# A decoder layer's start: x laid out by partition and taken two tiles at a time, and the first two key units multiplied together tile by tile

## The chip, the cores and the metric

The kernel runs on all 8 cores of one Trainium2 chip. Each core computes 64 of the 512 rows of the output. The metric is device microseconds of the slowest core. Three runs of the kernel before took 326.86, 327.17 and 327.19 us, median 327.17.

## The reference, cut to what matters

One decoder layer (DEPTH is 1) on x of 512 tokens by 1024 features, in float32. What the change touches is the first product, `x @ w_in`, of which the keys of all tokens are the first part that a core computes:

```python
def reference(x, mem, w_in, ...):
    for l in range(DEPTH):
        h = x @ w_in[l]
        fq, fk, fv, ff, dq, dk, dv, cq, ck, cv = jnp.split(h, split_points, axis=-1)
        fox_out = fox_attention(heads(fq, FOX_HEADS), heads(fk, FOX_HEADS), heads(fv, FOX_HEADS), ff, b_f[l])
        diff_out = diff_attention(dq.reshape(...), dk.reshape(...), heads(dv, DIFF_HEADS), diff_slopes, lam, ...)
        dil_out = dilated_mixture_attention(heads(cq, DIL_HEADS), heads(ck, DIL_HEADS), heads(cv, DIL_HEADS), dil_slopes)
        mix = jnp.concatenate([fox_out, diff_out, dil_out], axis=2).reshape(B, S, MIX_W) @ w_o[l]
        x = layer_norm(ALPHA * x + mix, ln1_g[l], ln1_b[l])
        x = layer_norm(ALPHA * x + memory_cross_attention(x, mem, ...), ln2_g[l], ln2_b[l])
        x = layer_norm(ALPHA * x + conv_glu_ffn(x, ...), ln3_g[l], ln3_b[l])
    return x
```

## The kernel before

Weights arrive as a stream of 512 KB units (`stream`, one strip of 128 x 1024 floats each) into a ring of 13 slots. The first units are four strips of keys (units 0 to 3), then four of values, then eight of queries. x arrives as `x_window`, the transposed x with the tokens of the core last, in 8 tiles of 128 features by 512 tokens, 256 KB each, into `x_raw`.

A product is made exact to nearly float32 by splitting both operands. ScalarE rounds a strip or a tile to the matmul's own format (`w_hi`, `x_hi`), VectorE or GpSimd subtracts the rounded from the raw (`w_lo`, `x_lo`), and TensorE (PE) adds three matmuls: high by high, high by low, low by high. So a key unit takes 8 tiles x 3 = 24 matmuls of 128x512, which sum in one PSUM bank: bank 0 for unit 0, bank 1 for unit 1, and so on. Units 2 and 3 have one matmul more per tile, for the forget gates (`gate_w`, L650).

There is no scheduler: each engine's instructions stand in the order in which they are written, and semaphores join the engines. Around the change the order is this.

- SyncE (SP) issues the loads: the first half of unit 0, tile 0 of x, the second half of unit 0, tiles 1 to 7, both halves of unit 1, then unit 2, the parameters (`cols`), units 3 and 4, the tables and so on. All go through one queue.
- ScalarE (L1162, L1166, L1170) rounds these pieces in the order in which they are issued, VectorE (L1465, L1470, L1475) subtracts in the same order. Then ScalarE rounds whole units (L1142).
- `low_by_vector` says who subtracts a whole unit: GpSimd (L614) for units 2 to 7, VectorE (L1457) later. GpSimd makes two bias rows between its units (L631, L633), which need the tables.
- PE runs 9 short matmuls on the identity matrix (L701), then unit 0 tile by tile, each tile waiting for its `x_lo`, then unit 1, 2 and 3 (all L675), then the values (L693).
- After its own pieces VectorE makes the gate weights (L1489, L1491, L1493) from `cols`.

When PE has ended a key unit, ScalarE and VectorE take the keys out of PSUM (L1148, L1508) and the unit's place in `w_hi` and `w_lo` is free for the unit four later.

Of the kernel before, what the change touches and what calls it, by code (L numbers as in the profile page):

```python
# [22 lines left out]
F32 = mybir.dt.float32  # L23
F32R = mybir.dt.float32r
ALU = mybir.AluOpType
ACT = mybir.ActivationFunctionType
# [3 lines left out]
P = 128  # L30
SEQ = 512
D = 1024
# [13 lines left out]
Q0 = SEQ - NQ  # L46
# [31 lines left out]

GROUPS = FT // 2
DOWN_LAG = 3  # L80
WARM_START, WARM_NORMS = 9, (5, 9)
UNITS = [("k", n) for n in range(4)] + [("v", n) for n in range(4)] + [("q", n) for n in range(KT)]
UNITS += [("v", n) for n in range(4, 8)] + [("k", n) for n in range(4, 8)]
# [67 lines left out]
def low_by_vector(n):  # L151

    if n < N_EARLY:
        return n < 2 or n >= VALUES_END[0]
    return True

# [125 lines left out]
def build_layer(nc, stream, x_window, x_query, mem_rows, mem_cols, params, tables, last_norm, gate_sums, out):  # L283
# [5 lines left out]
    def sem(name):  # L289
        return ctx.enter_context(nc.semaphore(name))  # L290

    with ctx:
# [112 lines left out]
        first_half_loaded = [sem(f"first_half_loaded{n}") for n in range(2)]  # L405
        first_half_hi = [sem(f"first_half_hi{n}") for n in range(2)]
        first_half_lo = [sem(f"first_half_lo{n}") for n in range(2)]
        x_loaded = [sem(f"x_loaded{k}") for k in range(KT)]
        cols_loaded = sem("cols_loaded")
        tables_loaded = sem("tables_loaded")  # L410
        xq_loaded = sem("xq_loaded")
# [142 lines left out]
        @block.sync  # L554
        def _(sp):
            def load(u):

                b = BEFORE[u]
                if b == -1:
                    sp.wait_ge(split_used, N_EARLY)  # L560
                elif b == -2:
                    sp.wait_ge(memo_done, 2 * KT)
                elif b in SPLIT_OF:
                    parts_wait(sp, SPLIT_OF[b])
                elif b is not None:
                    sp.wait_ge(direct_used, DIRECT_OF[b] + 1)
                sp.dma_start(slot(u), stream[u]).then_inc(slot_loaded[SLOT[u]], 16)

            half = STRIP // 2  # L570

            def load_first_half(u):
                sp.dma_start(slot(u)[:, 0:half], stream[u, :, 0:half]).then_inc(first_half_loaded[u], 16)

            def load_second_half(u):
                sp.dma_start(slot(u)[:, half:], stream[u, :, half:]).then_inc(slot_loaded[SLOT[u]], 16)

            def load_tokens(k):
                sp.dma_start(x_raw[:, k, :], x_window[k]).then_inc(x_loaded[k], 16)

            load_first_half(0)
            load_tokens(0)
            load_second_half(0)
            for k in range(1, KT):
                load_tokens(k)
            load_first_half(1)
            load_second_half(1)
            load(2)
            sp.dma_start(cols[:, :], params).then_inc(cols_loaded, 16)
# [12 lines left out]
        def _(pool):  # L602
# [29 lines left out]
                pool.wait_ge(bias_scaled, s + 1)  # L632
                pool.tensor_tensor(dst, dst, tab[:, 1, :], ALU.add).then_inc(bias_made, 1)  # L633

            for n in range(2, VALUES_END[0]):
                split_low(n)
                if n < 4:
                    make_bias(n - 2)
            make_bias(2)
            make_bias(3)  # L640
            pool.wait_ge(ident_made, 1)
# [2 lines left out]
        def _(pe):  # L644
# [10 lines left out]
            def key_value_unit(n, half, between=None):  # L655
# [5 lines left out]
                if kind == "k":  # L661
# [2 lines left out]

                        pe.wait_ge([v_evac_act, v_evac_vec][bank % 2], 2 + bank // 2 + 1)
                    for k in range(4 * half, 4 * half + 4):
                        if n <= 1 and k == 0:
                            pe.wait_ge(first_half_lo[n], 1)
                        if n <= 1 and k == KT // 2:
                            parts_wait(pe, n)  # L670
                        if n == 0:
                            pe.wait_ge(x_lo_done, k + 1)
                        rows = slice(k * P, (k + 1) * P)
                        for t, (w, x) in enumerate([(hi, x_hi), (hi, x_lo), (lo, x_hi)]):
                            mm = pe.matmul(ps[:, bank, :], w[:, rows], x[:, k, :], start=(k == 0 and t == 0),  # L675
                                           stop=(k == KT - 1 and t == 2))
                        if n in (2, 3):
                            forget_logits(n - 2, k)
# [26 lines left out]
                key_value_unit(n, 1)  # L705

            pe.wait_ge(ident_made, 1)
            warm_up(WARM_START)

            for n in range(4):
                whole_unit(n)

            whole_unit(4)
# [413 lines left out]
        def _(act):  # L1129
# [35 lines left out]
                act.wait_ge(slot_loaded[SLOT[n]], 16)  # L1165
                act.activation(part(True, n)[:, half:], slot(n)[:, half:], ACT.Copy).then_inc(part_hi, 1)  # L1166

            def round_tokens(k):
                act.wait_ge(x_loaded[k], 16)
                act.activation(x_hi[:, k, :], x_raw[:, k, :], ACT.Copy).then_inc(x_hi_done, 1)  # L1170

            round_first_half(0)
            round_tokens(0)
            round_second_half(0)
            for k in range(1, KT):
                round_tokens(k)
            round_first_half(1)
            round_second_half(1)
            for n in range(2, PARTS):
                round_strip(n)  # L1180
            act.wait_ge(lam_summed, 2)
# [253 lines left out]
        def _(vec):  # L1435
# [34 lines left out]
                vec.tensor_tensor(part(False, n)[:, half:], slot(n)[:, half:], part(True, n)[:, half:].bitcast(F32),  # L1470
                                  ALU.subtract).then_inc(part_lo_vec, 1)

            def low_tokens(k):
                vec.wait_ge(x_hi_done, k + 1)
                vec.tensor_tensor(x_lo[:, k, :], x_raw[:, k, :], x_hi[:, k, :].bitcast(F32), ALU.subtract)\  # L1475
                    .then_inc(x_lo_done, 1)

            low_first_half(0)
            low_tokens(0)
            low_second_half(0)  # L1480
            for k in range(1, KT):
                low_tokens(k)
            low_first_half(1)
            low_second_half(1)

            vec.wait_ge(cols_loaded, 16)
# [4 lines left out]
            vec.wait_ge(gate_w_split, 2)  # L1492
            vec.tensor_tensor(gate_w[:, :, GATE_LO:], given, gate_w[:, :, 0:FOX].bitcast(F32), ALU.subtract)\  # L1493
               .then_inc(gate_w_split, 1)
            w = HD // 2
            for n in range(2):
                a = COL_LAM + 2 * n * w
# [372 lines left out]
def build_program(nc):  # L1870
    def given(name, shape):
        return nc.dram_tensor(name, shape, F32, kind="ExternalInput").ap()

    stream = given("stream", [N_UNITS, P, STRIP])
    x_window = given("x_window", [KT, P, SEQ])
    x_query = given("x_query", [NQ, D])
    mem_rows = given("mem_rows", [P, MT, D])
    mem_cols = given("mem_cols", [P, KT, MEM])
    params = given("params", [P, N_COLS])
    tables = given("tables", [NQ, 3, SEQ])  # L1880
    last_norm = given("last_norm", [P, 2, D // 2])
    gate_sums = nc.dram_tensor("gate_sums", [FOX, SEQ], F32, kind="Internal").ap()
    out = nc.dram_tensor("out", [OWN, D], F32, kind="ExternalOutput").ap()
    build_layer(nc, stream, x_window, x_query, mem_rows, mem_cols, params, tables, last_norm, gate_sums, out)
# [106 lines left out]
```

## Time and profile before

| | us |
|---|---|
| median of 3 runs | 327.17 |
| the profiled execution | 327.32 |
| its span on the slowest core (core 6) | 325.4 |
| spans of the 8 cores | 323.1 to 325.4 |
| PE busy on core 6 | 307.8 (95%) |
| VectorE, ScalarE, GpSimd busy | 205.6, 171.8, 24.0 |
| granted clock, mean of a core | 0.986 to 0.996 |

The execution's time is 1.9 us above the span, which runs from the first to the last instruction of the slowest core. Engines in the rows: PE is TensorE's matmul, PEld its weight load, DVE is VectorE, ACT ScalarE, POOL GpSimd, SPq SyncE's issue of loads.
### The profile page before, as it was taken

To read this page: it belongs to the slowest core of one execution; us is meant where nothing else is said; L and a number is where in the kernel's file an instruction comes from. 1 tells how busy PE (TensorE), PEld (TensorE's weight loads), DVE (VectorE), ACT (ScalarE), POOL (GpSimd) and SP (SyncE) were. 2 spreads that over 40 slices of the span, in tenths; PEclk is the share of its full clock that TensorE was granted. 3 is DMA by queue.
4 is the path that set the end of the run, shared out by engine and by line. 5 is a ranking of instruction groups with operands and counts; after the bars stand their busy time and mean duration, and the time that the engine had idled before them with its cause. 6 is when DMAs were issued, how large, how long until landed. Compare 5 with 4: busy or idle time off the path is not lost.

```text
span 325.4 us, 4770 instructions; the slowest of 8 cores (323.1 to 325.4 us)
## 1 busy us (share of the span) xinstructions
PE 307.8 (95%) x1725; PEld 211.1 (65%) x1725; DVE 205.6 (63%) x422; ACT 171.8 (53%) x311; POOL 24.0 (7%) x21
## 2 busy tenths in 40 slices
PE   6799999999998999998999999899898999999991
PEld 5587788666776877665369999776565555555530
DVE  2751144596959468796014447778799998886243
ACT  3743122585456245560125557574499977776350
POOL 0039812300000000000000000000000000000000
PEclk9599999999999999999999999999999999999998
DMA  6999976298100032377999970999999999999401
GB/s 168 321 279 365 326 266 197 68 285 293 66 0 0 2 129 67 129 251 234 311 333 328 350 265 1 323 306 333 335 333 354 303 331 335 345 341 313 183 1 32
DMA packets 21157, 74.89 MB, mean 230 GB/s; under 512 B 2373, under 2 KB 2501, under 8 KB 20813
## 3 DMA queue, kind: packets, MB, share of 16 engines
q1 hardware_dynamic: 20538, 71.30, 66.9%
q10 hardware_dynamic: 597, 3.30, 3.3%
q8 instruction: 13, 0.21, 0.3%
q14 instruction: 9, 0.07, 0.1%
HBM read 74.32 MB, written 0.27 MB: 229 GB/s over the span
## 4 chain that ended last, share of the span: by engine, by line
PE 83%; DVE 6%; ACT 4%; issue 3%; DMA 2%; SPq 0%; ACTq 0%; DVEq 0%
PE ps L1067 15%; PE ps L675 15%; PE ps L693 12%; PE ps L736 10%; PE ps L1096 6%; PE ps L939 4%; PE ps L867 4%; PE ps L999 3%; PE ps L774 2%; PE ps L950 2%; DMA x_raw<-x_window 2%; PE ps L983 2%; DVE w_lo L1457 2%; PE ps L814 2%; PE ps L789 1%
## 5 line engine op out<-in xcount | busy, mean ns | idle before, releaser
L1142 ACT ACTIVATE w_hi<-ring 128x1024 fp32r<-128x1024 f32 x51 | 53.5, 1061 | 33.8 <-PE ps L675 12.7
L1457 DVE TENSOR_TENSOR w_lo<-ring,w_hi 128x1024 fp32r<-128x1024 f32 x45 | 54.3, 1230 | 10.7 <-ACT w_hi L1142 9.7
L675 PE MATMUL ps<-x_hi,w_hi 128*128 128x512 f32 x64 | 27.1, 424 | 4.6 <-DVE x_lo L1475 3.5
L675 PE MATMUL ps<-x_hi,w_lo 128*128 128x512 f32 x64 | 26.0, 406 | 0.0
L675 PE MATMUL ps<-x_lo,w_hi 128*128 128x512 f32 x64 | 26.0, 406 | 0.0
L693 PE MATMUL ps<-w_hi,x_hi 128*128 128x512 f32 x64 | 25.9, 404 | 0.0
L693 PE MATMUL ps<-w_hi,x_lo 128*128 128x512 f32 x64 | 25.0, 391 | 0.0
L693 PE MATMUL ps<-w_lo,x_hi 128*128 128x512 f32 x64 | 25.0, 390 | 0.0
L1219 ACT ACTIVATE prob_rows<-prob_rows,neg_max 66x512 f32<-66x512 f32 x20 | 14.3, 717 | 13.7 <-DVE neg_max L1579 13.7
L1508 DVE TENSOR_TENSOR k_lo<-ps,k_hi 128x512 fp32r<-128x512 f32 x8 | 5.5, 691 | 25.3 <-ACT k_hi L1148 25.3
L1391 ACT ACTIVATE bias_rows<-ps,cols 128x64 f32<-128x64 f32 x44 | 15.0, 403 | 11.3 <-PE ps L1076 11.3
L675 PEld LDWEIGHTS ps<-x_hi,w_hi 128*128 128x128 f32 x64 | 12.7, 198 | 10.3 <-DVE x_lo L1475 3.6
L1067 PE MATMUL ps<-w_hi,in_hi 128*66 128x512 f32 x44 | 17.8, 404 | 0.4 <-ACT in_hi L1287 0.4
L1579 DVE CUSTOM_DVE_ANT_0 prob_rows<-ps,bias_rows 66x512 f32<-66x512 f32 x20 | 13.0, 684 | 7.5 <-issue 7.1
L1067 PE MATMUL ps<-w_hi,in_lo 128*66 128x512 f32 x44 | 17.3, 393 | 0.0
L1067 PE MATMUL ps<-w_lo,in_hi 128*66 128x512 f32 x44 | 17.3, 392 | 0.0
L614 POOL TENSOR_TENSOR w_lo<-ring,w_hi 128x1024 fp32r<-128x1024 f32 x6 | 14.3, 2398 | 18.1 <-ACT w_hi L1142 18.1
L1809 DVE SCALAR_TENSOR_TENSOR bias_rows<-ps,cols,bias_rows 128x64 f32<-128x64 f32 x44 | 10.3, 277 | 8.1 <-ACT bias_rows L1391 8.1
L1457 DVE TENSOR_TENSOR w_lo_more<-ring,w_hi_more 128x1024 fp32r<-128x1024 f32 x11 | 13.4, 1220 | 2.9 <-ACT w_hi_more L1142 2.9
L693 PEld LDWEIGHTS ps<-w_hi,x_hi 128*128 128x128 f32 x64 | 12.0, 188 | 4.9 <-issue 2.5
L867 PE MATMUL ps<-ring,tab_rows 128*68 128x512 f32 x32 | 14.2, 593 | 0.5 <-DVE tab_rows L1698 0.5
L1457 DVE TENSOR_TENSOR w_lo_last<-ring,w_hi_last 128x1024 fp32r<-128x1024 f32 x11 | 13.4, 1220 | 2.0 <-ACT w_hi_last L1142 1.8
(246 smaller groups left out, 664.2 us busy)
## 6 DMA issues: line engine op xcount, KB each, us to landing
ring<-stream SPq DMA_DIRECT2D x97, 512.0 KB, 10.5
extra<-stream SPq DMA_DIRECT2D x19, 512.0 KB, 11.6
prob_rows<-stream SPq DMA_DIRECT2D x6, 512.0 KB, 11.4
forget_rows<-stream SPq DMA_DIRECT2D x6, 512.0 KB, 13.2
x_raw<-x_window SPq DMA_DIRECT2D x8, 256.0 KB, 7.9
ring<-stream SPq DMA_DIRECT2D x4, 256.0 KB, 7.2
mem_t<-mem_cols ACTq DMA_DIRECT2D x1, 1024.0 KB, 10.7
mem_tok<-mem_rows ACTq DMA_DIRECT2D x1, 1024.0 KB, 15.3
```

Source lines behind the costliest of these rows:

```text
L614: pool.tensor_tensor(part(False, n), slot(u), part(True, n).bitcast(F32), ALU.subtract).then_inc(part_lo_pool, 1)
L675: mm = pe.matmul(ps[:, bank, :], w[:, rows], x[:, k, :], start=(k == 0 and t == 0), stop=(k == KT - 1 and t == 2))
L693: mm = pe.matmul(ps[:, tok, :], x[:, 2 * q + k, ts], w[:, cs], start=(q == 0 and k == 0 and t == 0), stop=(q == 3 and k == 1 and t == 2))
L736: mm = pe.matmul(ps[0:width, banks[h], :], x[:, n, 0:width], w[:, cs], start=(n == 0 and t == 0 and fresh), stop=(n == KT - 1 and t == 2))
L867: mm = pe.matmul(ps[0:NX, MQ_BANKS[h], :], x1[:, n, :], slot(u)[:, 512 * h:512 * (h + 1)], start=(n == 0), stop=(n == KT - 1))
L939: mm = pe.matmul(ps[:, MEMQ_BANKS[j % 2], h * NQ:h * NQ + WIDE], slot(u)[:, c:c + P], act_flat[:, f * NQ:f * NQ + WIDE], start=(k == 0), s ...
L1067: mm = pe.matmul(ps[0:NQ, UP_BANKS[i % 2], :], x[:, k, 0:NQ], w[:, cs], start=(k == 0 and t == 0), stop=(k == KT - 1 and t == 2))
L1096: mm = pe.matmul(ps[OWN * h:OWN * (h + 1), DOWN_BANK, :], gated[:, i, :], slot(u)[:, 512 * h:512 * (h + 1)], start=False, stop=(i == FT - ...
L1142: act.activation(part(True, n), slot(u), ACT.Copy).then_inc(part_hi, 1)
L1219: act.activation(row, row, ACT.Exp, bias=neg_max[:, m:m + 1], scale=-1.0, accum_out=den[:, m:m + 1]).then_inc(exp_done, 1)
L1391: ins = act.activation(conv[:, i % 2, j, :], ps[:, UP_T_BANKS[g][i % 2], j % 2 * NQ + HALO:(j % 2 + 1) * NQ], ACT.Identity, bias=col(COL_C ...
L1457: vec.tensor_tensor(part(False, n), slot(u), part(True, n).bitcast(F32), ALU.subtract)\
```

## The change

- `x_window` is laid out as [128 partitions, 8 tiles, 512 tokens] instead of [8 tiles, 128, 512], so that several tiles can be loaded at once, in one row of each partition.
- x is loaded, rounded and subtracted in five groups of tiles: 0, then 1 and 2, then 3, then 4 and 5, then 6 and 7 (`X_GROUPS`).
- The order of the pieces on SP, ScalarE and VectorE is now: first half of unit 0, tile 0, first half of unit 1, tiles 1 and 2, tile 3, second half of unit 0, second half of unit 1, tiles 4 and 5, tiles 6 and 7.
- PE multiplies units 0 and 1 together: for each group the tiles of unit 0, then the same tiles of unit 1 (`first_keys`).
- Unit 2's remainder is subtracted by VectorE, behind the gate weights, instead of by GpSimd. GpSimd's first unit is unit 3, and its two bias rows stand behind units 3 and 4.

```diff
+X_GROUPS = [(0, 1), (1, 3), (3, 4), (4, 6), (6, 8)]
...
-        return n < 2 or n >= VALUES_END[0]
+        return n < 3 or n >= VALUES_END[0]
...
-            def load_tokens(k):
-                sp.dma_start(x_raw[:, k, :], x_window[k]).then_inc(x_loaded[k], 16)
+            def load_tokens(g):
+                ks = slice(*X_GROUPS[g])
+                sp.dma_start(x_raw[:, ks, :], x_window[:, ks, :]).then_inc(x_loaded[g], 16)
 
             load_first_half(0)
             load_tokens(0)
+            load_first_half(1)
+            load_tokens(1)
+            load_tokens(2)
             load_second_half(0)
-            for k in range(1, KT):
-                load_tokens(k)
-            load_first_half(1)
             load_second_half(1)
+            load_tokens(3)
+            load_tokens(4)
             load(2)
...
-            for n in range(2, VALUES_END[0]):
+            for n in range(3, VALUES_END[0]):
                 split_low(n)
-                if n < 4:
-                    make_bias(n - 2)
+                if n < 5:
+                    make_bias(n - 3)
...
+            def first_keys(n, k):
+
+                hi, lo = part(True, n), part(False, n)
+                rows = slice(k * P, (k + 1) * P)
+                for t, (w, x) in enumerate([(hi, x_hi), (hi, x_lo), (lo, x_hi)]):
+                    mm = pe.matmul(ps[:, n, :], w[:, rows], x[:, k, :], start=(k == 0 and t == 0),
+                                   stop=(k == KT - 1 and t == 2))
+                if k == KT - 1:
+                    mm.then_inc(split_used, 1)
+
             pe.wait_ge(ident_made, 1)
             warm_up(WARM_START)
-
-
-            for n in range(4):
+            for g, (k0, k1) in enumerate(X_GROUPS):
+                for n in range(2):
+                    for k in range(k0, k1):
+                        if k == 0:
+                            pe.wait_ge(first_half_lo[n], 1)
+                        elif k == KT // 2:
+                            parts_wait(pe, n)
+                        if n == 0 and k == k0:
+                            pe.wait_ge(x_lo_done, g + 1)
+                        first_keys(n, k)
+
+
+            for n in (2, 3):
                 whole_unit(n)
...
-            def round_tokens(k):
-                act.wait_ge(x_loaded[k], 16)
-                act.activation(x_hi[:, k, :], x_raw[:, k, :], ACT.Copy).then_inc(x_hi_done, 1)
+            def round_tokens(g):
+                ks = slice(*X_GROUPS[g])
+                act.wait_ge(x_loaded[g], 16)
+                act.activation(x_hi[:, ks, :], x_raw[:, ks, :], ACT.Copy).then_inc(x_hi_done, 1)
...
                .then_inc(gate_w_split, 1)
+            split_low(2)
             w = HD // 2
```

ScalarE's and VectorE's pieces are reordered as SP's are. PE at the start of unit 0, before, with what each matmul waits for (`x_lo_done`: a tile of x is split; `first_half_lo0`: the first half of unit 0):

```order
L675 MATMUL ps<-x_hi,w_hi 128x512 [waits x_lo_done,first_half_lo0]
L675 MATMUL ps<-x_lo,w_hi 128x512
L675 MATMUL ps<-x_hi,w_lo 128x512
L675 MATMUL ps<-x_hi,w_hi 128x512 [waits x_lo_done]
L675 MATMUL ps<-x_lo,w_hi 128x512
L675 MATMUL ps<-x_hi,w_lo 128x512
L675 MATMUL ps<-x_hi,w_hi 128x512 [waits x_lo_done]
```

PE at the same place in the changed kernel (`first_half_lo1`: the first half of unit 1):

```order
L711 MATMUL ps<-x_hi,w_hi 128x512 [waits x_lo_done,first_half_lo0]
L711 MATMUL ps<-x_lo,w_hi 128x512
L711 MATMUL ps<-x_hi,w_lo 128x512
L711 MATMUL ps<-x_hi,w_hi 128x512 [waits first_half_lo1]
L711 MATMUL ps<-x_lo,w_hi 128x512
L711 MATMUL ps<-x_hi,w_lo 128x512
L711 MATMUL ps<-x_hi,w_hi 128x512 [waits x_lo_done]
```

Before, three matmuls stand ahead of the second wait for x; now six do, the second three of them unit 1's, and the wait that follows is for two tiles. SP's loads at the start of the program, before:

```order
L573 DMA ring<-stream 128x512
L579 DMA x_raw<-x_window 128x512
L576 DMA ring<-stream 128x512
L579 DMA x_raw<-x_window 128x512 x7
L573 DMA ring<-stream 128x512
L576 DMA ring<-stream 128x512
L567 DMA ring<-stream 128x1024
```

And in the changed kernel (L574 is a first half, L577 a second half, L581 tiles of x):

```order
L574 DMA ring<-stream 128x512
L581 DMA x_raw<-x_window 128x512
L574 DMA ring<-stream 128x512
L581 DMA x_raw<-x_window 128x1024
L581 DMA x_raw<-x_window 128x512
L577 DMA ring<-stream 128x512 x2
L581 DMA x_raw<-x_window 128x1024 x2
L568 DMA ring<-stream 128x1024
```

Nine loads stand ahead of unit 2 where twelve stood, with the same bytes; unit 1's first half has moved from the eleventh place to the third.

## Rows read from the trace of the kernel before

**Rows 1.** The page, chain that ended last, share of the span by engine
```profile
PE 83%; DVE 6%; ACT 4%; issue 3%; DMA 2%; SPq 0%; ACTq 0%; DVEq 0%
```
**Rows 2.** Span and mean granted clock of the fastest and the slowest core
```profile
core 3: 323.1 us, clock 0.990
core 6: 325.4 us, clock 0.986
```
**Rows 3.** Chain of waits, core 6: start us, us, what
```profile
2.13 6.60 DMA x_raw<-x_window
...
8.75 0.64 ACT x_hi L1170
...
9.41 0.70 DVE x_lo L1475
...
10.16 13.83 PE ps L675 x48
...
38.17 10.93 PE ps L693 x48
```
**Rows 4.** Chain of waits, core 3
```profile
35.85 10.93 PE ps L693 x48
```
**Rows 5.** PE's timeline, core 6: start, us, what [idle before, releaser]
```profile
6.10 0.47 PE L675 MATMUL ps<-x_hi,w_hi 128*128 128x512 f32 x1 [0.37 <-DVE x_lo L1475]
...
10.76 0.63 PE L675 MATMUL ps<-x_lo,w_hi 128*128 128x512 f32 x1
11.18 0.63 PE L675 MATMUL ps<-x_hi,w_lo 128*128 128x512 f32 x1
...
16.10 0.39 PE L675 MATMUL ps<-x_hi,w_lo 128*128 128x512 f32 x1
16.33 0.40 PE L675 MATMUL ps<-x_hi,w_hi 128*128 128x512 f32 x1
...
23.15 0.39 PE L675 MATMUL ps<-x_hi,w_hi 128*128 128x512 f32 x1
```
**Rows 6.** Slices of core 6: from:to, us, busy per engine, PEclk, DMA share, GB/s
```profile
9.00:10.00 1.00, 0.00 (x0) 0.00 (x0) 0.72 (x2) 0.87 (x2) 0.00 (x0) 0.51 0.70 227
...
15.00:16.00 1.00, 1.00 (x4) 0.79 (x3) 1.00 (x2) 0.95 (x2) 0.00 (x0) 0.57 0.97 311
```
**Rows 7.** ScalarE's timeline, core 6
```profile
7.78 0.63 ACT L1166 ACTIVATE w_hi<-ring 128x512 fp32r<-128x512 f32 x1 [2.55 <-DMA ring<-stream]
...
9.51 0.63 ACT L1170 ACTIVATE x_hi<-x_raw 128x512 fp32r<-128x512 f32 x1
...
14.11 0.63 ACT L1170 ACTIVATE x_hi<-x_raw 128x512 fp32r<-128x512 f32 x1 [0.42 <-DMA x_raw<-x_window]
...
16.84 1.06 ACT L1142 ACTIVATE w_hi<-ring 128x1024 fp32r<-128x1024 f32 x1 [0.78 <-DMA ring<-stream]
```
**Rows 8.** ScalarE's timeline, core 2, tile 2 of x
```profile
9.85 0.63 ACT L1170 ACTIVATE x_hi<-x_raw 128x512 fp32r<-128x512 f32 x1 [0.28 <-DMA x_raw<-x_window]
```
**Rows 9.** Second half of unit 1, core 6: its issue, and us to landing
```profile
7.09 0.59 SPq L576 DMA_DIRECT2D ring<-stream  x1
...
ring<-stream SPq DMA_DIRECT2D x1, 256.0 KB, 8.3
```
**Rows 10.** The page, costliest groups: a whole unit's subtraction on VectorE
```profile
L1457 DVE TENSOR_TENSOR w_lo<-ring,w_hi 128x1024 fp32r<-128x1024 f32 x45 | 54.3, 1230 | 10.7 <-ACT w_hi L1142 9.7
```
**Rows 11.** Slices of core 2, columns as in rows 6
```profile
11.00:12.00 1.00, 1.00 (x4) 0.65 (x3) 0.81 (x2) 0.06 (x1) 0.00 (x0) 0.59 0.67 223
...
14.00:15.00 1.00, 1.00 (x4) 0.86 (x4) 1.00 (x2) 0.96 (x2) 0.00 (x0) 0.71 1.01 348
```
**Rows 12.** Timeline of core 6, GpSimd and VectorE
```profile
17.99 2.40 POOL L614 TENSOR_TENSOR w_lo<-ring,w_hi 128x1024 fp32r<-128x1024 f32 x1 [16.52 <-ACT w_hi L1142]
...
18.24 2.19 DVE L1491 CAST gate_w<-cols 128x32 fp32r<-128x32 f32 x1
```

More of the change, by code:

```diff
@@ L407, in build_layer @@
         first_half_lo = [sem(f"first_half_lo{n}") for n in range(2)]
-        x_loaded = [sem(f"x_loaded{k}") for k in range(KT)]
+        x_loaded = [sem(f"x_loaded{g}") for g in range(len(X_GROUPS))]
         cols_loaded = sem("cols_loaded")
@@ L666, in key_value_unit @@
                     for k in range(4 * half, 4 * half + 4):
[L667 to L672, printed above, removed]
                         rows = slice(k * P, (k + 1) * P)
@@ L1166, in round_second_half @@
                 act.activation(part(True, n)[:, half:], slot(n)[:, half:], ACT.Copy).then_inc(part_hi, 1)
-            def round_tokens(k):
-                act.wait_ge(x_loaded[k], 16)
-                act.activation(x_hi[:, k, :], x_raw[:, k, :], ACT.Copy).then_inc(x_hi_done, 1)
+            def round_tokens(g):
+                ks = slice(*X_GROUPS[g])
+                act.wait_ge(x_loaded[g], 16)
+                act.activation(x_hi[:, ks, :], x_raw[:, ks, :], ACT.Copy).then_inc(x_hi_done, 1)
             round_first_half(0)
             round_tokens(0)
+            round_first_half(1)
+            round_tokens(1)
+            round_tokens(2)
             round_second_half(0)
-            for k in range(1, KT):
-                round_tokens(k)
-            round_first_half(1)
             round_second_half(1)
+            round_tokens(3)
+            round_tokens(4)
             for n in range(2, PARTS):
@@ L1471, in low_second_half, with low_tokens @@
                                   ALU.subtract).then_inc(part_lo_vec, 1)
-            def low_tokens(k):
-                vec.wait_ge(x_hi_done, k + 1)
-                vec.tensor_tensor(x_lo[:, k, :], x_raw[:, k, :], x_hi[:, k, :].bitcast(F32), ALU.subtract)\
+            def low_tokens(g):
+                ks = slice(*X_GROUPS[g])
+                vec.wait_ge(x_hi_done, g + 1)
+                vec.tensor_tensor(x_lo[:, ks, :], x_raw[:, ks, :], x_hi[:, ks, :].bitcast(F32), ALU.subtract)\
                     .then_inc(x_lo_done, 1)
@@ L1479, in _ @@
             low_tokens(0)
+            low_first_half(1)
+            low_tokens(1)
+            low_tokens(2)
             low_second_half(0)
-            for k in range(1, KT):
-                low_tokens(k)
-            low_first_half(1)
             low_second_half(1)
+            low_tokens(3)
+            low_tokens(4)
             vec.wait_ge(cols_loaded, 16)
@@ L1874, in build_program @@
     stream = given("stream", [N_UNITS, P, STRIP])
-    x_window = given("x_window", [KT, P, SEQ])
+    x_window = given("x_window", [P, KT, SEQ])
     x_query = given("x_query", [NQ, D])
@@ L1981 @@
         end = (core + 1) * OWN
-        window = np.ascontiguousarray(np.concatenate([x_t[:, end:], x_t[:, :end]], axis=1)).reshape(KT, P, SEQ)
-        in_maps.append({**shared, "x_window": window,
-                        "x_query": np.ascontiguousarray(window.reshape(D, SEQ)[:, Q0:].T),
+        window = np.concatenate([x_t[:, end:], x_t[:, :end]], axis=1)
+        in_maps.append({**shared, "x_window": np.ascontiguousarray(window.reshape(KT, P, SEQ).transpose(1, 0, 2)),
+                        "x_query": np.ascontiguousarray(window[:, Q0:].T),
                         "params": lay_out_params(a, core), "tables": shape_tables(core)})
```

## The prediction

> **What bounds the kernel now.** I read the page first: TensorE (PE) is 83% of the chain that ended last [rows 1]. Then the list of cores: the slowest is core 6 with 325.4 us, the fastest core 3 with 323.1 [rows 2]. Then the chain of waits on both, for the place where they differ. Core 6 reaches the first values matmul (L693) at 38.17 us [rows 3], core 3 at 35.85 [rows 4]. 325.4 - 38.17 = 287.2 and 323.1 - 35.85 = 287.3: behind that point every core takes the same time, so the 2.3 us between them arise before it, and what the change does there passes into the end one for one. The slowest core decides, so the question is when the slowest core reaches it.
>
> On core 6 the stretch is as follows. Three matmuls run from 6.10 (unit 0, tile 0 of x), then PE waits. x tile 1 lands at 2.13 + 6.60 = 8.73, ScalarE rounds it in 0.64, VectorE subtracts in 0.70, and from 10.16 PE runs without a break [rows 3, 5]. Unit 2 starts at 23.15 [rows 5]; I call this moment T. From T to 38.17 are the 64 matmuls of units 2 and 3, 15.0 us, which the change leaves alone. Between 10.16 and T are 45 matmuls. At first they start 0.42 us apart (10.76, 11.18), at the end 0.23 apart (16.10, 16.33) [rows 5]: I use 0.427 and 0.2265. The granted clock explains it: 0.51 in the slice from 9 to 10 us, full again within 15 to 16, where the mean is 0.57 [rows 6]. If the level is 0.5 below and 1 above, the fall is at 9.0 and the rise at 15.86. So core 6 worked at 1.2 GHz for 5.7 us, about 13 matmuls, and lost 13 x 0.2 = 2.7 us. 45 x 0.2265 = 10.2, and 10.16 + 10.2 + 2.7 = 23.1, which agrees with T.
>
> **The change part by part.**
>
> *PE order.* The 48 matmuls stay 48. Before, 3 run with tile 0 and 45 need tile 1 and later. Now tile 0 gives 6 (3 of unit 0, 3 of unit 1 once its first half is there), and 42 wait for the pair of tiles 1 and 2. Moving three matmuls ahead of the wait saves 0.7 us at 2.4 GHz or 1.3 at 1.2.
>
> *Loads.* The bytes are the same and the order differs. I take the landing by bytes queued ahead: unit 1's first half now sits third, where the second half of unit 0 was rounded from 7.78 on [rows 7]. The pair lands when 1280 KB are in, where tile 2 did: it was rounded from 9.51 on core 6 and from 9.85 on core 2 [rows 7, 8]. The row length also changes, 2 KB to 4 KB for the pairs. From 8.73 to 7.09 + 8.3 = 15.39 ten loads of 256 KB in 2 KB rows landed, 0.67 us each; the next, 512 KB in 4 KB rows, was rounded from 16.84, so it landed at 16.82, 1.43 us later or 0.71 per 256 KB [rows 3, 7, 9]. So I take no gain for longer rows or for three fewer issues. Bounds: at best a pair lands with its first tile, 0.8 us earlier (8.73 for 9.5); at worst it is held as the third load was, for which ScalarE stood idle 2.55 us [rows 7].
> The Trainium skill (DMA: Bandwidth & Descriptors, section Bandwidth) says to batch DMAs to 1 MiB or more to get at least 75% of the peak rate. By that rule the pairs would land earlier, and the sum would be that of the second rival below; the two spacings just given do not bear it out here.
>
> *Two tiles at a time.* A 128x1024 rounding takes 1.06 us and a subtraction 1.23 [rows 7, 10], against 0.64 and 0.70 for one tile. From landing to matmul it is 0.02 + 1.06 + 0.03 + 1.22 + 0.05 = 2.4 us, against 8.73 to 10.16 = 1.4. So on core 6 the long run of matmuls starts at 9.5 + 2.4 = 11.9 instead of 10.16: 1.7 later, with 3 matmuls less to do. Later pairs are covered: 18 matmuls of tiles 1 to 3 take PE from 11.9 to at least 16.0; tiles 4 and 5 land where tile 7 did (14.1) [rows 7] and are ready at 16.5, so at most 0.5 us of waiting, and none at the low clock. The last pair lands at 15.39 and is ready at 17.8, ahead of its turn.
>
> *The clock, core 6.* PE now has a second burst of three matmuls at 7.76 + 1.4 = 9.2, and is otherwise idle to 11.9. Where the clock fell at 9.0 it had run three matmuls in the 3 us before, and it does the same now. With fall and rise as they were: 11.9 to 15.86 gives 4.0 / 0.427 = 9.3 matmuls, the other 32.7 take 7.4, and T = 23.3, against 23.15. The later start is nearly all paid by the three matmuls moved ahead and by the shorter work at the low clock.
>
> *The clock, core 2.* Here the level fell at 11.18 (0.59 in 11 to 12) and was back at 14.58 (0.71 in 14 to 15) [rows 11], a low stretch of 3.4 us, half as long as core 6's 6.8. In core 2 PE was at work through the whole stretch; in core 6 it stood idle for the first 1.1 us of it (9.0 to 10.16). After the change core 2 starts at 9.85 + 2.35 = 12.2, so it is idle 1.0 us after the fall, as core 6 was. With its short stretch: 2.4 / 0.427 = 5.6 matmuls low, 36.4 x 0.2265 = 8.2, T = 22.8. With a stretch as long as core 6's, to 18.0: 5.8 / 0.427 = 13.7, 28.3 x 0.2265 = 6.4, T = 24.4.
> Among eight cores the slowest is then between 23.3 and 24.4. I take the middle, 23.9, since whether some core draws the long stretch at a late start is chance: T + 0.75.
>
> *VectorE and GpSimd.* Unit 2's remainder moves to VectorE: 1.23 us behind the gate weights, which stood at 18.24 [rows 12]. The cast there took 2.19 us beside GpSimd's 2.40 us subtraction of unit 2 [rows 12], which is now gone from that time. VectorE is done near 20, and even with the slow cast near 22, ahead of 23.3. The wait of the key remainders queued behind it on VectorE is for matmuls that end at T. GpSimd starts with unit 3, needed 7.4 us after T, and has one strip less. Cost nothing, gain nothing, since PE did not wait for either.
>
> *Sum.* The profiled execution took 327.32 us, 1.9 above its span; + 0.75 gives 328.1. The median shown is 0.15 lower, so I forecast 328.0.
>
> **The rivals.**
> - *No change.* The short stretches stay short on the late cores. T is 23.3 at most, or pairs land a few tenths earlier: 327.2. For it: core 6 itself gives 23.3. Against it: it takes luck on all of eight cores.
> - *Faster.* Pairs come 0.8 us earlier, as by the best bound. Core 6 starts at 11.1: 4.8 / 0.427 = 11.1 matmuls low, 30.9 x 0.2265 = 7.0, T = 22.9; core 2 at 11.4 with the short stretch: 7.4 low, 34.6 x 0.2265 = 7.8, T = 22.4. If the clock did not fall at all, 11.9 + 9.5 + 0.5 = 21.9. Between these lies 22.3, or 326.3. Were PE free at each landing, T would be 15.39 + 2.4 + 12 x 0.2265 = 20.5, but 42 matmuls behind 11.9 exclude that.
> - *Much slower.* The slow start of the queue, in which the third load kept ScalarE waiting 2.55 us [rows 7], now holds the pair. If it lands at 12.0 on a late core, PE starts at 14.4 and 42 x 0.2265 = 9.5 give 23.9 with no low clock; with 5 to 10 matmuls at 1.2 GHz it is 24.9 to 25.9: about 329.3. It decides from a landing after 10.5 us. The Trainium skill (DMA: Bandwidth & Descriptors, section Latency and other measured facts) tells of slow copies where rows lie a large power of two apart in HBM; x's rows are now 16 KB apart, no load in the trace has that pitch, and it would act as this rival.
>
> **How the numbers follow.** Forecast 328.0 with its own range 327.6 to 328.8: 0.45. Much slower 0.08. No change 0.27. Faster 0.20. A measurement of this kernel tells 0.2% (0.65 us) from no change. Slower by more: 0.5, the forecast and the third rival less the forecast's lowest part, which lies within 0.65 us of before. Within: 0.3. Faster: 0.2. The range that leaves out 2 in 10 cuts half of the faster case and the end of the much slower one: 326.3 to 329.0.
>
> **What would show it.** On every core span minus the first L693 start should stay 287.2. The three matmuls of unit 1 should stand alone near 9.2, and the long run should start 2.4 us behind the landing of tiles 1 and 2, near 12. The granted clock should be 0.5 for a stretch of 3.4 or 6.8 us on the slow cores, and the long stretch should be found on late cores such as core 2. It is wrong if the pair lands before 9 us on the slow cores, if PE waits for unit 2's remainder, or if the clock stays full through the two short bursts.

## The result, and the profile after

The changed kernel takes 329.4 us (median of 20 runs, 328.23 to 330.64); the kernel before took 327.6 us on the same chips (median of 20). The ratio is 1.0049 with a 95% interval of 1.0035 to 1.0063: the change costs 1.6 us (the two medians themselves lie 1.8 apart; the ratio is the one used here). The forecast was 328.0 with a range to 329.0, so it had the sign and about half of the size, and the time lies outside the range. Of the 1.4 us between 328.0 and 329.4, 0.4 is the base: the forecast started from 327.17, and the kernel before took 327.6 in these 20 runs. The ratio leaves out executions that fell in a slower state of the chip, as the 354.5 and 358.4 us of the kernel before.

The page of the profiled execution after (328.85 us) says:

```profile
span 326.9 us, 4761 instructions; the slowest of 8 cores (324.9 to 326.9 us)
...
PE 84%; DVE 5%; ACT 4%; issue 3%; DMA 2%; SPq 0%; DVEq 0%; ACTq 0%
...
x_raw<-x_window SPq DMA_DIRECT2D x3, 512.0 KB, 8.9
```

The chain's shares stand as in [rows 1]; the shares of a whole program tell nothing here. The list of cores, the fastest and the two slowest:

```profile
core 0: 326.9 us, clock 0.985
core 1: 324.9 us, clock 0.994
...
core 7: 326.9 us, clock 0.977
```

Against [rows 2] the fastest core is 1.8 us later and the slowest 1.5. The chain of waits on core 7, which answers to [rows 3] (start us, us, what; L711 are the matmuls of units 0 and 1, L691 the values):

```profile
2.12 7.80 DMA x_raw<-x_window
...
9.94 1.07 ACT x_hi L1189
...
11.03 1.24 DVE x_lo L1497
...
12.31 12.61 PE ps L711 x42
...
39.79 10.93 PE ps L691 x48
```

326.9 - 39.79 = 287.1, as the 287.2 of before. All of the loss lies ahead of that point. The pair of tiles 1 and 2 lands at 9.92, is rounded in 1.07, subtracted in 1.24, and the long run of 42 matmuls starts at 12.31. Core 0 waits for the same pair, which lands later there, and its run of 42 matmuls is shorter, since fewer of them are slow:

```profile
2.12 8.40 DMA x_raw<-x_window
...
12.92 11.67 PE ps L711 x42
```

**What T is made of.** T is the start of unit 2, as in the prediction. For each core I counted on PE's timeline, from the first matmul on x to T, the steps from one start to the next: those of 0.33 to 0.65 us (a matmul at the slow pace, 0.2 us more than the fast 0.2265) and those above 0.65 us (PE waits). T is then, roughly, the start of the first matmul on x, plus the waits, plus 0.2 for each slow step, plus 48 fast steps of 0.2265. Means over the 8 cores of one profiled execution; the landing is issue plus time to landing in the row of the load with which 1280 KB are in (tile 2 before, the pair after). The third row is a second profiled execution of the changed kernel, from experiment 3:

| kernel | first matmul | landing | waits, sum | slow steps | T, mean | T, latest |
|---|---|---|---|---|---|---|
| before | 6.57 | 8.79 | 2.69 | 10.8 | 22.17 | 23.15 |
| after (328.85 us) | 6.64 | 9.86 | 4.33 | 10.6 | 23.88 | 24.77 |
| after, again (330.61 us) | 7.93 | 10.55 | 3.05 | 12.8 | 24.45 | 26.49 |

In the first execution T is 1.7 us later in the mean, 1.6 at the latest core, which is what the time lost. The slow steps are as many as before and the waits have grown by 1.64 us, nearly the whole loss. Before, the long run waited for tile 1, which landed at 8.05 in the mean; now it waits for the pair. That is 0.74 us for tile 2 (8.79 less 8.05), 1.07 for the pair's later landing, and 1.0 for its longer way to PE (2.4 us for 1.4), together 2.8, less what the three matmuls moved ahead give back (0.7 to 1.3 by the prediction's sum). The second execution divides otherwise: tile 0 of x was late too (6.40 for 5.05 in the mean), so the first matmul started 1.4 us later, and the waits grew by 0.4 only. So the split between waiting and a late start belongs to the single execution; that x lands late is in both.

### The profile page after: what moved, and what is told of

Read it like the earlier page. It is cut to its first block, busy times and chain, and to the rows that moved or that the text cites. A ratio compares the mean times of both kernels' runs of the same rounds, so it can differ in the third digit from the quotient of the medians.

```text
span 326.9 us, 4761 instructions; the slowest of 8 cores (324.9 to 326.9 us)
## 1 busy us (share of the span) xinstructions
PE 308.6 (94%) x1725; PEld 211.1 (65%) x1725; DVE 206.1 (63%) x420; ACT 170.8 (52%) x308; POOL 21.5 (7%) x20
## 4 chain that ended last, share of the span: by engine, by line
PE 84%; DVE 5%; ACT 4%; issue 3%; DMA 2%; SPq 0%; DVEq 0%; ACTq 0%
PE ps L1085 16%; PE ps L691 12%; PE ps L673 10%; PE ps L754 10%; PE ps L1114 6%; PE ps L957 4%; PE ps L885 4%; PE ps L711 4%; PE ps L1017 3%; DMA x_raw<-x_window 2%; PE ps L792 2%; PE ps L968 2%; PE ps L1001 2%; DVE w_lo L1478 2%; PE ps L832 2%
## 5 line engine op out<-in xcount | busy, mean ns | idle before, releaser
L1478 DVE TENSOR_TENSOR w_lo<-ring,w_hi 128x1024 fp32r<-128x1024 f32 x46 | 55.4, 1225 | 10.7 <-ACT w_hi L1160 9.8
L691 PE MATMUL ps<-w_hi,x_hi 128*128 128x512 f32 x64 | 25.9, 405 | 0.0
L691 PE MATMUL ps<-w_lo,x_hi 128*128 128x512 f32 x64 | 25.0, 390 | 0.0
L691 PE MATMUL ps<-w_hi,x_lo 128*128 128x512 f32 x64 | 25.0, 390 | 0.0
L673 PE MATMUL ps<-x_hi,w_hi 128*128 128x512 f32 x48 | 19.5, 407 | 1.1 <-ACT v_tok L1171 1.1
L673 PE MATMUL ps<-x_hi,w_lo 128*128 128x512 f32 x48 | 18.8, 392 | 0.0
L673 PE MATMUL ps<-x_lo,w_hi 128*128 128x512 f32 x48 | 18.8, 392 | 0.0
L691 PEld LDWEIGHTS ps<-w_hi,x_hi 128*128 128x128 f32 x64 | 12.0, 188 | 4.9 <-issue 2.5
L691 PEld LDWEIGHTS ps<-w_hi,x_lo 128*128 128x128 f32 x64 | 12.0, 188 | 2.6
L618 POOL TENSOR_TENSOR w_lo<-ring,w_hi 128x1024 fp32r<-128x1024 f32 x5 | 12.0, 2396 | 24.4 <-ACT w_hi L1160 24.4
## 6 DMA issues: line engine op xcount, KB each, us to landing
prob_rows<-stream SPq DMA_DIRECT2D x6, 512.0 KB, 11.4
mem_t<-mem_cols ACTq DMA_DIRECT2D x1, 1024.0 KB, 11.4
```

What stands on the lines that cost most here:

```text
L691: mm = pe.matmul(ps[:, tok, :], x[:, 2 * q + k, ts], w[:, cs], start=(q == 0 and k == 0 and t == 0), stop=(q == 3 and k == 1 and t == 2))
L1478: vec.tensor_tensor(part(False, n), slot(u), part(True, n).bitcast(F32), ALU.subtract)\
```

## Experiments

Every ratio is to the kernel before, from runs on the same chip, with its 95% interval. 0.001 is 0.33 us.

**1. The layout alone.** The kernel before with single tiles and its own order, only x_window laid out by partition, so that the rows of a tile lie 16 KB apart instead of 2 KB.

```diff
-                sp.dma_start(x_raw[:, k, :], x_window[k]).then_inc(x_loaded[k], 16)
+                sp.dma_start(x_raw[:, k, :], x_window[:, k, :]).then_inc(x_loaded[k], 16)
-    x_window = given("x_window", [KT, P, SEQ])
+    x_window = given("x_window", [P, KT, SEQ])
```

> The kernel before with the new layout of x_window alone ([128, 8, 512]); tiles still loaded one by one, 2 KB rows, now 16 KB apart. In the changed kernel the last piece ahead of unit 2 landed at 16.3 us (mean of 8 cores) against 15.2 before, and the pair of tiles 1 and 2 at 9.9 against 8.8. Theory P (the 16 KB pitch of the rows slows x's loads): the last of the twelve pieces lands near 16.3 and the time is 0.8 to 1.2 us above before. Theory L (a 512 KB load in 4 KB rows is held longer in the slow start of the queue, the layout is innocent): landing at 15.2, same time as before within 0.3 us.

Measured: 328.94 us, 1.0041 [1.0022, 1.0061]. The same kernel was run once more later, beside the padded ones:

> The 16 KB pitch with single tiles once more, on the same chip as the padded two: 1.0 to 1.6 us above before under both theories; if it is not, the first run was chance.

Measured: 329.48 us, 1.0059 [1.0042, 1.0077]. So the layout alone costs 1.3 to 1.9 us. Its chain of waits in the second run, slowest core (2):

```profile
2.12 9.84 DMA x_raw<-x_window
...
13.39 13.97 PE ps L675 x48
```

Tile 1 lands at 11.96 where it landed at 8.73 in [rows 3], and PE starts 3.2 us later. Over the cores tile 2 landed at 10.31 and 10.89 in the mean of the two runs, against 8.79, and T's mean is 23.62 and 24.18. Tile 0 is late as well, 5.97 and 6.57 against 5.05. The waits between matmuls hardly grew (2.73 and 2.87 against 2.69): the whole start moved.

**2. The same layout with another pitch.** Rows of 16 KB padded to 18 and to 20 KB; the loads read the same bytes in the same order.

```diff
-    x_window = given("x_window", [P, KT, SEQ])
+    x_window = given("x_window", [P, KT + 1, SEQ])
```

> The kernel before with the new layout for single tiles, rows padded to a pitch of 18 KB. Its 16 KB form was 1.35 us above before, with the last of twelve pieces at 16.0 us. Power of two: landing near 15.3, time within 0.3 us of before. Far apart: landing near 16, time 1 us or more above before.

> The same with a pitch of 20 KB. Power of two: as at 18 KB, within 0.3 us of before. Far apart: 1 us or more above.

Measured: 18 KB 327.24 us, 0.9986 [0.9976, 0.9995]; 20 KB 328.32 us, 1.0012 [1.0000, 1.0024]. The cost is gone, or nearly. The 18 KB kernel's chain of waits, core 1, the latest of its cores:

```profile
2.11 6.71 DMA x_raw<-x_window
...
10.25 14.19 PE ps L675 x48
```

Tile 1 lands at 8.82 here, near the 8.73 of [rows 3]. Tile 2's mean is 9.35 and 9.57, most of the way back. The last piece ahead of unit 2 is not back: 16.07 and 15.88, against 15.20 before and 16.00 in experiment 1. PE has work then, so I take it that only the early landings count.
The Trainium skill (DMA: Bandwidth & Descriptors, section Latency and other measured facts) gives rates that fall with the row pitch from 512 KiB up (207 GB/s there, 103 at 4 MiB), and says that a pad of a few KiB restores the rate. The pad works here too; but here 16 KB, a far smaller power of two, costs 1.3 to 1.9 us of a kernel's start, as these runs show.

The pad was also tried in the changed kernel itself:

> The changed kernel with x's rows padded from 16 KB to 18 KB apart in HBM. If a pitch that is a power of two is what slows x's loads, tiles 1 and 2 land near 9.0 as in the packed run, and the time is about 0.7 us above before. If it is that the rows are far apart at all (each load touches 2 MB of HBM instead of 256 or 512 KB), landing stays near 9.9 and the time 1.6 us above before.

Measured: 328.96 us, 1.0022 [0.9997, 1.0047], against the change's 1.0049 [1.0035, 1.0063]. The intervals overlap, so this run alone doesn't show a gain; it agrees with the packed one that follows.

**3. The change without the pitch.** The changed kernel, with each pair of tiles packed in an array of its own, so that its rows of 4 KB follow each other.

```diff
-                sp.dma_start(x_raw[:, ks, :], x_window[:, ks, :]).then_inc(x_loaded[g], 16)
+                src = x_window[{1: 0, 3: 1, 4: 2}[g]] if g in (1, 3, 4) else x_window[3][:, {0: 0, 2: SEQ}[g]:{0: SEQ, 2: 2 * SEQ}[g]]
+                sp.dma_start(x_raw[:, ks, :].rearrange("p k t -> p (k t)"), src).then_inc(x_loaded[g], 16)
...
-    x_window = given("x_window", [P, KT, SEQ])
+    x_window = given("x_window", [KT // 2, P, 2 * SEQ])
```

> The changed kernel with x packed so that the rows of a pair lie 4 KB apart, one behind the other (tiles 0 and 3: 2 KB rows 4 KB apart). All orders as changed. Theory P: tiles 1 and 2 land at 8.8 instead of 9.9, and the time falls by 0.8 to 1.0 us against the changed kernel, to about 0.8 us above before (my forecast's mechanism alone). Theory L: landing at 9.9 and 1.6 us above before, as the changed kernel.

Measured: 328.08 us, 1.0021 [1.0002, 1.0040], or 0.7 us. The pairs land at 9.00 in the mean, 0.86 earlier than in the changed kernel. The changed kernel was run once more beside experiments 1 and 2:

> The changed kernel on this chip, as the scale for the others: 1.2 to 2.0 us above before, the pair landing near 9.9 us and the last pair near 16.3.

Measured: 329.5 us, 1.0050 [1.0036, 1.0063]. So of the 1.6 us the pitch has about 0.9 and the rest of the change 0.7. By the two intervals the 0.9 is uncertain by about 0.8. The landings in single executions scatter too much to settle it: a kernel of experiment 8 with the old layout had tile 2 at 9.78 in the mean, in an execution of 328.53 us where its median is 326.66. The ratios carry the argument, and experiments 1 and 2 most of it.

**4. Only the pairs.** The order and the matmuls of before, x loaded, rounded and subtracted in the five groups, packed as in experiment 3.

```diff
+X_GROUPS = [(0, 1), (1, 3), (3, 4), (4, 6), (6, 8)]
...
-                act.activation(x_hi[:, k, :], x_raw[:, k, :], ACT.Copy).then_inc(x_hi_done, 1)
+                act.activation(x_hi[:, ks, :], x_raw[:, ks, :], ACT.Copy).then_inc(x_hi_done, 1)
...
-                            pe.wait_ge(x_lo_done, k + 1)
+                            pe.wait_ge(x_lo_done, [g for g, (a, b) in enumerate(X_GROUPS) if a <= k < b][0] + 1)
```

> The kernel before with x loaded, rounded and subtracted in the five groups of the change, rows of a pair packed 4 KB apart (so without the slow pitch), the order of the pieces and PE's order as before. If the pair alone delays the start, the long run of matmuls starts 1.5 to 1.8 us later (a landing 0.7 later and 1.0 more to split), with part of it taken up by the wait for unit 1's first half: 0.6 to 1.3 us above before. If interleaving is what costs in the packed run, this one is the same as before.

Measured: 329.07 us, 1.0046 [1.0028, 1.0064]. The pairs alone cost 1.5 us. Between this run and experiment 3 lie the interleaving of the two units, the new order and unit 2's move: 0.8 us back (1.0046 to 1.0021), in intervals that overlap. Waits 3.79, T's mean 24.06.

**5. Pairs loaded together, split one by one.** Experiment 3, with one rounding and one subtraction for each tile.

```diff
+                for k in range(*X_GROUPS[g]):
+                    act.activation(x_hi[:, k, :], x_raw[:, k, :], ACT.Copy).then_inc(x_hi_done, 1)
...
-                        if n == 0 and k == k0:
-                            pe.wait_ge(x_lo_done, g + 1)
+                        if n == 0:
+                            pe.wait_ge(x_lo_done, k + 1)
```

> The packed run (0.7 us above before) with the pairs still loaded together, but rounded and subtracted one tile at a time. The first tile of the pair is then ready 1.4 us behind the landing instead of 2.4. Theory (the later start is what costs, one for one or somewhat less): 0.5 to 1.0 us below the packed run, about as before. Rival (the late landing of the pair is all): as the packed run.

Measured: 327.14 us, 0.9984 [0.9964, 1.0004]: 1.2 us less than experiment 3, uncertain by about 0.9, for one edit. Its chain of waits, core 0:

```profile
1.64 5.97 DMA ring<-stream
...
9.05 13.48 PE ps L712 x45
```

PE starts its long run with unit 1's first half and does not stop for the pair at all. Waits 1.91, T's mean 21.74, against 3.27 and 23.14 in experiment 3.

**6. Single tiles in the new order.** All of the change's orders and unit 2 on VectorE, x in single tiles and in the old layout. It was timed twice, on two chips.

```diff
-X_GROUPS = [(0, 1), (1, 3), (3, 4), (4, 6), (6, 8)]
+X_GROUPS = [(k, k + 1) for k in range(KT)]
```

> The changed orders (first half of unit 1 third, units 0 and 1 multiplied together tile by tile, unit 2 subtracted by VectorE) with x in its old layout and one tile at a time. If what costs is the pair (its late landing, and 2.4 instead of 1.4 us from landing to matmul), the long run of matmuls starts where it did before (tile 1 lands third from 1024 KB, 8.2 us, start near 9.7) with three matmuls less to do: 0.5 to 1.0 us below before. If the interleaving itself costs (two short bursts, more low clock), it is 0.3 to 1 us above before.

> The single tiles in the old layout with the changed orders once more, in more rounds: 0.4 to 1.0 us below before, as the first time (0.9977). If that was chance, the interval holds 1.

Measured: 326.79 us, 0.9977 [0.9958, 0.9997], and 326.22 us, 0.9956 [0.9938, 0.9974]. Faster than both kernels, by 0.7 to 1.4 us against before and 2.4 to 3.0 against the change. Core 7 of the first run, chain of waits:

```profile
1.19 5.70 DMA x_raw<-x_window
...
8.41 13.91 PE ps L712 x48
```

Tile 0 is the last thing that this core waits for. T's mean is 21.49 and 20.84. In the second run the chain of the slowest core, 0, goes back to tile 4, which is the 24 matmuls before T:

```profile
4.50 9.45 DMA x_raw<-x_window
13.97 0.64 ACT x_hi L1190
14.63 0.70 DVE x_lo L1499
...
15.47 7.15 PE ps L712 x24
```

**7. Unit 2 on VectorE alone.** The kernel before with the change's edit of `low_by_vector`, of GpSimd's loop and `split_low(2)`, nothing else.

> The kernel before with nothing changed but unit 2's subtraction moved from GpSimd to VectorE (and GpSimd's bias rows one unit later). I costed it at nothing: same as before within 0.3 us. Rival: it takes away a hidden wait for GpSimd's subtraction of unit 3 on some cores, and is 0.3 us or more faster.

Measured: 327.96 us, 0.9998 [0.9967, 1.0028]. No cost and no gain shows, to within 1 us. The trace of the changed kernel is the finer witness: from T until 60 us PE's timeline has no idle time on any core, so it did not wait for unit 2's remainder or for GpSimd.

**8. The slow pace filled with other work.** Matmuls on the identity matrix behind tile 0 keep PE busy until the next tile comes: 12 calls of two matmuls each in the kernel before; 4 and 2 in the kernel of experiment 6; 5 and 10 in the changed one.

```diff
+                        if n == 0 and k == 1:
+                            warm_up(12)
```

> The kernel before with 12 more identity matmuls between tile 0 and tile 1 of unit 0, about 2.9 us at the full clock, in PE's idle time. If the low clock costs the slowest core 2.7 us of its 23.15, the matmuls keep their 0.23 us and the time falls by 1.0 to 1.5 us (less than 2.7 because PE then catches up with unit 1's first half, ready near 16). Rival: the clock falls all the same, and the time is the same or up to 0.5 us longer because the added matmuls stand in the way on cores where tile 1 comes early.

Measured: 327.52 us, 0.9998 [0.9972, 1.0024]. The slow steps fell from 10.8 to 2.4 of a core, worth 8.4 x 0.2 = 1.7 us, and the steps above 0.65 us, with the added matmuls in them, grew from 2.69 to 4.33 us. T's mean came 0.2 earlier. Two things took back what the pace gave. On cores 4 to 7 PE met a later wait, for tile 4 of x, in a step of 1.4 to 2.1 us. On cores 0 and 3 the added matmuls themselves ran slowly (24 in 4.0 us, where cores 4 and 5 took 2.8), and the long run started 2.9 and 2.5 us after tile 1 was ready. And on the two slowest cores, 4 and 5, something else stood behind. Core 5, chain of waits:

```profile
10.01 16.19 DMA tab_rows<-tables
...
26.28 0.62 POOL bias_rows L631
...
26.98 1.29 POOL bias_rows L633
28.27 2.35 POOL w_lo L614
```

GpSimd waits for the tables, makes the bias rows and only then subtracts unit 3. PE waits for it:

```profile
30.66 0.50 PE L677 MATMUL ps<-x_hi,w_hi 128*128 128x512 f32 x1 [1.19 <-POOL w_lo L614]
```

The same with unit 2 moved to VectorE, which takes GpSimd's first unit off that chain:

> The kernel before with the 12 identity matmuls of the last run and, besides, unit 2 subtracted by VectorE as in the changed kernel. In the last run the clock stayed high, yet on its slowest cores PE waited 1.2 us for GpSimd's subtraction of unit 3, which stood behind a bias row that waits for the tables. Theory: with unit 3 ahead of the bias rows that wait is gone and the saved clock shows: 0.7 to 1.3 us below before. Rival (the high clock is worth nothing because PE waits for the first half of unit 1 instead): same as before, as in the last run.

Measured: 328.06 us, 0.9981 [0.9948, 1.0014]. This decides nothing: the interval holds both no change and 1.7 us of gain. In the kernel of experiment 6:

> Single tiles in the old layout with the changed orders, which was 0.7 us below before, and identity matmuls in PE's two early gaps: 4 behind unit 0's tile 0 and 2 behind unit 1's. If the low clock is what still costs its slowest cores, they lose most of it: 1.5 to 2.3 us below before (the bound is then unit 2's remainder, ready near 20). If the loads bind, it stays at 0.5 to 0.8 us below.

Measured: 326.66 us, 0.9962 [0.9930, 0.9994], not to be told from experiment 6 itself. In the changed kernel:

> The changed kernel with identity matmuls in its two gaps, 5 and 10. The profile of it shows a low clock from 8.5 us on in its slowest core for 10 us. If the low clock is part of the loss, the time falls by 1 to 1.8 us against the changed kernel, to about before. If the late pair is all, it stays at 1.4 to 1.8 us above before.

Measured: 330.46 us, 1.0069 [1.0041, 1.0098]. Slow steps 3.2 instead of 10.6, and no gain. Core 6, PE's timeline, shows why:

```profile
9.39 0.77 PE L711 MATMUL ps<-x_hi,w_hi 128*128 128x512 f32 x1 [3.65 <-DVE x_lo L1499]
...
10.81 2.34 PE L699 MATMUL ps<-ident 128*128 128x128 f32 x10
...
14.14 2.39 PE L699 MATMUL ps<-ident 128*128 128x128 f32 x20
16.29 0.47 PE L711 MATMUL ps<-x_hi,w_hi 128*128 128x512 f32 x1
```

The first matmul on tile 0 started at 9.39 here, late, since its load landed at 7.86. So PE still had 10 and 20 added matmuls to do, from 10.81 to 12.79 and from 14.14 to 16.29. The pair had landed at 9.90, and PE came to it at 16.29. A filler of fixed length suits one arrival only.

## Why the prediction missed

**Held.** The pass-through: span minus the first values matmul is 287.0 to 287.5 on every core. The terms of the pair's way to PE: 0.02 + 1.07 + 0.02 + 1.24 + 0.04 = 2.4 us on core 7. Later pairs hidden on the slow cores: core 7 runs its 42 matmuls without a stop (core 1, the fastest, did wait for the second pair, 1.3 us where the prediction allowed 0.5). VectorE and GpSimd at nothing: PE's timeline after T, and experiment 7. That the pair's latency outweighs the three matmuls moved ahead: splitting two tiles in one piece was put at 1.0 us and measured at 1.2 (experiment 5). With packed pairs the whole costs 0.7 us, where 0.8 was forecast. That agreement is in part luck, since the clock step below failed too.

**Failed: the landing of the pair.** "The pair lands when 1280 KB are in, where tile 2 did", 9.5 and 9.85. It landed at 9.86 in the mean against 8.79 for tile 2, and at 10.53 and 10.56 on cores 0 and 4 against 9.80 and 9.82 on the two latest before. The step took the bytes and the row length into account and left the pitch of the rows at no price. Experiments 1 and 2 show that the pitch costs: alone 1.3 to 1.9 us in the kernel before, and a pad removes it. In the changed kernel packing takes 0.9 us off, uncertain by 0.8. It stood in the text as part of the rival *much slower*, at 0.08, priced by a landing at 12.0. The mechanism was that one, with about half the delay (1.07 us, where 12.0 for 9.85 makes 2.2), and the range ended below its 329.3. In the second execution it came whole: on core 7 tile 0 landed at 9.48 and the pair at 12.29, the long run started at 14.68, and T was 26.49. With no load of that pitch in the trace, the cost was an unknown, and an unknown widens the range; a chance of 0.08 took it for nearly excluded.

**A count in that step was wrong.** From 8.73 to 15.39 not ten loads of 256 KB landed but eight (tiles 2 to 7 and the two halves of unit 1). That is 0.83 us each, against 0.71 per 256 KB in the 4 KB rows. So the two spacings did point to a gain from longer rows, and the reason given for "no gain" falls. "No gain" was right all the same, by luck: with packed pairs in 4 KB rows (experiment 3) the 1792 KB between the pair and the last piece ahead of unit 2 took 6.4 us in the mean (9.0 to 15.4), and before, in 2 KB rows, also 6.4 (8.8 to 15.2).

**Failed: the low stretch on core 6.** "With fall and rise as they were" left 9.3 slow matmuls of the long run, T = 23.3. Core 6 is the clean test, since its pair landed at 9.65 and its run started at 12.05, both as forecast (9.5, 11.9). PE's timeline, core 6, after:

```profile
12.05 0.80 PE L711 MATMUL ps<-x_hi,w_hi 128*128 128x512 f32 x1 [3.61 <-DVE x_lo L1497]
12.64 0.63 PE L711 MATMUL ps<-x_lo,w_hi 128*128 128x512 f32 x1
...
18.19 0.41 PE L711 MATMUL ps<-x_hi,w_lo 128*128 128x512 f32 x1
18.43 0.40 PE L711 MATMUL ps<-x_hi,w_hi 128*128 128x512 f32 x1
```

The slow pace ended at 18.19, not at 15.86, after 14 steps, and T was 24.60. The granted clock of core 6 shows both edges (columns as in [rows 6]):

```profile
11.00:12.00 1.00, 0.00 (x0) 0.00 (x0) 1.00 (x2) 0.25 (x1) 0.00 (x0) 0.69 1.12 277
...
17.00:18.00 1.00, 1.00 (x4) 0.81 (x3) 0.65 (x2) 0.58 (x1) 0.00 (x0) 0.50 0.86 279
18.00:19.00 1.00, 1.00 (x5) 0.76 (x5) 0.84 (x1) 0.41 (x1) 0.00 (x0) 0.90 1.01 369
```

Worked out as in the prediction, 0.69 puts the fall at 11.4 and 0.90 the rise at 18.2. Before they stood at 9.0 and 15.86. So the stretch kept its length of 6.8 us and came 2.4 us later, together with the work. Unit 1's three matmuls had run ahead of it, from 7.47 (forecast near 9.2). Core 7 lies outside what the prediction allowed, a stretch of 3.4 or 6.8 us:

```profile
8.00:9.00 1.00, 0.59 (x2) 0.00 (x0) 0.65 (x1) 0.32 (x1) 0.00 (x0) 0.54 1.02 389
...
18.00:19.00 1.00, 1.00 (x5) 0.84 (x4) 0.92 (x5) 0.25 (x1) 0.00 (x0) 0.84 0.93 332
```

It was at 0.50 in between, so low from 8.1 to 18.3, and 16 of its steps were slow. Core 2 did show the long stretch that the prediction expected there, 6.8 us, but from 8.9 to 15.8 by its slices and not up to 18.0; it had 9 slow steps and T at 23.81.

So a late start was not paid back by a shorter slow stretch: 10.8 slow steps before, 10.6 after in the mean. The text hedged this with core 2's case (24.4) and took the middle, 23.9; the slowest of eight cores is not the middle of a core's two cases, it is the late end. How much each error weighs is not settled. In the first execution the two latest cores, 7 and 6, had their pairs at 9.92 and 9.65, near the forecast, and T at 24.77 and 24.60 by 16 slow steps each, while cores 0 and 4, with the late landings, had T at 24.43 and 24.34: there the slow stretch made the excess over 23.9. In the second execution every pair landed after 9.95, and late landings and up to 17 slow steps came together. The medians speak for the landing: with packed rows the time came out at the forecast.
The Trainium skill (TensorE: Matmul & The Clock Gate, section Part 1: The HAM clock gate) says that the number of slow matmuls at a start differs from run to run and is not to be fitted. The cores agree: 7 to 14 slow steps before, 6 to 16 after in the first execution and 6 to 17 in the second.

**The rivals.** *Faster* is excluded: neither pairing the loads nor the longer rows brought the pair earlier, packed or not (9.00 and 9.86 against 8.79). *No change* needed T at 23.3 at most on every core; six of eight were later, core 6 at 24.60.

**The parts, by these runs.** The interleaving of the units and the new order, with unit 2's move, are a gain of 0.7 to 1.4 us. Splitting the pairs in one piece costs 1.2 of it, the 16 KB pitch 0.9 more, loading them together between nothing and 0.9 (0.9984 against 0.9977 and 0.9956, intervals that overlap), and unit 2's move nothing that shows. These are steps between neighbouring runs, so their middles add up to the 1.6 us by themselves; each ratio is uncertain by about 0.002 (0.7 us), and each step by 0.8 to 0.9. Why the 16 KB pitch is slow at this point of the program no run tells beyond the pads: it stays open whether it is the memory's layout or the cores' reading at the same time.

## What to carry to other kernels

Where an engine waits for the first operand, the piece should be as small as the chain of load, rounding and subtraction allows: here two tiles in one saved three issues and cost 1.2 us in the splitting alone. A new layout of an input is a change of its own, with its own run, before it is joined with what it is meant to make possible; of this change the order was worth keeping and the layout and the pairs ate it. A part whose cost no row shows belongs in the range at its full size. And one execution's trace tells where a core waited, not how a loss divides: a second trace of the same kernel divided it differently.

## What the runs showed of the hardware

- A row pitch of 16 KB for loads of 256 KB on eight cores at once: +1.3 and +1.9 us; 18 KB: -0.5; 20 KB: +0.4. Tile 2 landed 1.5 and 2.1 us later (10.31 and 10.89 against 8.79), in one execution each.
- The first loads of a core scatter widely, whatever the kernel: tile 0 of x landed between 4.29 and 6.86 us in the execution before, and as late as 9.48 in the second execution of the changed kernel.
- A stretch at the low clock can move with the work: on core 6 it lay at 9.0 to 15.9 us before and at 11.4 to 18.2 after, 6.8 us each time. Over the cores of the changed kernel its length went up to 10.2 us (core 7).
- The granted clock does not always show the pace. In experiment 4 the slowest core, 0, has a mean of 0.997, and its slices say 1.00 from 8 us on:

```profile
core 0: us, PE busy (x) PEld busy (x) DVE busy (x) ACT busy (x) POOL busy (x), PEclk, DMA share, GB/s
...
12.00:13.00 1.00, 0.75 (x2) 0.66 (x3) 0.79 (x2) 0.02 (x1) 0.00 (x0) 1.00 1.07 383
...
15.00:16.00 1.00, 1.00 (x4) 0.81 (x3) 0.62 (x2) 1.00 (x2) 0.00 (x0) 1.00 0.94 284
```

Yet its matmuls start 0.43 us apart up to 17.96, and 0.23 from there:

```profile
12.25 0.79 PE L678 MATMUL ps<-x_hi,w_hi 128*128 128x512 f32 x1 [4.09 <-DVE x_lo L1480]
12.84 0.63 PE L678 MATMUL ps<-x_lo,w_hi 128*128 128x512 f32 x1
13.27 0.63 PE L678 MATMUL ps<-x_hi,w_lo 128*128 128x512 f32 x1
...
17.53 0.61 PE L678 MATMUL ps<-x_hi,w_hi 128*128 128x512 f32 x1
17.96 0.42 PE L678 MATMUL ps<-x_lo,w_hi 128*128 128x512 f32 x1
18.22 0.39 PE L678 MATMUL ps<-x_hi,w_lo 128*128 128x512 f32 x1
18.45 0.40 PE L678 MATMUL ps<-x_hi,w_hi 128*128 128x512 f32 x1
```

  The distance of two starts is therefore the safer reading of the pace; the clock's column is a second witness.
- A fast pace won by added matmuls showed no gain: 8.4 slow steps fewer on each core in experiment 8, and a ratio of 0.9998 [0.9972, 1.0024]. PE met later waits instead, for x, for the added matmuls' own end, or for GpSimd.
